# The second score pass of dilated attention as two 64-row tiles of TensorE

## What was changed

The second pass keeps only hi of q times lo of k, which leaves out lo of q times lo of k. It contracts over 64 rows. The lower 512 keys use rows 0 to 63 of the array and the upper 512 keys rows 64 to 127, each into its own PSUM bank. For that, a second copy of hi of q (qh) is loaded on partitions 64 to 127, and lo of k (kl) is loaded with the lower keys on partitions 0 to 63 and the upper keys on 64 to 127. A head's operands come in 14 loads where there were 8, with the same bytes. One value buffer moves to another place in SBUF. The order of the matmuls within a tile becomes: both halves of the first pass, then both halves of the second. Mixer B's scores are as before.

```diff
-OPS_A, OPS_B = 8, 4
+OPS_A, OPS_B = 14, 4
...
-        q2 = [place(f"q2{i}", [P, S], F32R, R_C + 12 * i) for i in range(2)]
-        k2 = [place(f"k2{i}", [P, 2, S], F32R, R_C + 4 + 12 * i) for i in range(2)]
-        v2_a = [place(f"v2a{i}", [P, NT, P], F32R, R_C + 24 + 4 * i) for i in range(2)]
+        q2 = [place(f"q2{i}", [P, S], F32R, R_C + 14 * i) for i in range(2)]
+        k2 = [place(f"k2{i}", [P, S], F32R, R_C + 4 + 14 * i) for i in range(2)]
+        kl = [place(f"kl{i}", [P, HALF], F32R, R_C + 8 + 14 * i) for i in range(2)]
+        qh = [place(f"qh{i}", [P, S], F32R, R_C + 10 + 14 * i) for i in range(2)]
+        v2_a = [place(f"v2a{i}", [P, NT, P], F32R, (R_C + 28, R_X + 16)[i]) for i in range(2)]
...
                             sp.dma_start(q2[e][to].bitcast(F32), d_qa[a, r, rows, :]).then_inc(s_opa[e], 16)
-                            sp.dma_start(k2[e][to].bitcast(F32),
-                                         d_ka[:, r, rows, :].rearrange("a p n -> p a n")).then_inc(s_opa[e], 16)
+                            sp.dma_start(k2[e][to].bitcast(F32), d_ka[0, r, rows, :]).then_inc(s_opa[e], 16)
+                            sp.dma_start(kl[e][to].bitcast(F32),
+                                         d_ka[1, r, rows, a * HALF:(a + 1) * HALF]).then_inc(s_opa[e], 16)
+                    for r in range(2):
+                        to = slice(HA + r * 32, HA + (r + 1) * 32)
+                        sp.dma_start(qh[e][to].bitcast(F32), d_qa[0, r, rows, :]).then_inc(s_opa[e], 16)
...
-                def passes_a(e, q, k):
-                    return [(q2[e][:, q], k2[e][:, 0, k]), (q2[e][:, q], k2[e][:, 1, k])]
+                def scores_a(e, q, dst):
+                    for half in range(2):
+                        k = slice(half * HALF, (half + 1) * HALF)
+                        pe.matmul(dst[:, k], q2[e][:, q], k2[e][:, k], start=True, stop=False)
+                    pe.matmul(dst[:, 0:HALF], q2[e][0:HA, q], kl[e][0:HA, :], start=False, stop=True)
+                    return pe.matmul(dst[:, HALF:S], qh[e][HA:P, q], kl[e][HA:P, :], start=False, stop=True)
...
                 def scores(mixer, e, t):
                     q = slice(t * P, (t + 1) * P)
-                    for half in range(2):
-                        k = slice(half * 512, half * 512 + 512)
-                        mm = product(pair[t % 2][:, k], mixer[0](e, q, k))
-                    mm.then_inc(s_sc, 1)
+                    mixer[0](e, q, pair[t % 2][:]).then_inc(s_sc, 1)
```

More of the change, by code:

```diff
@@ L569, in _, with scores_b @@
                 end(pe)
-                def passes_a(e, q, k):
-                    return [(q2[e][:, q], k2[e][:, 0, k]), (q2[e][:, q], k2[e][:, 1, k])]
+                def scores_a(e, q, dst):
[4 more added lines that the diff above has]
+                    return pe.matmul(dst[:, HALF:S], qh[e][HA:P, q], kl[e][HA:P, :], start=False, stop=True)
+                def scores_b(e, q, dst):
+                    for half in range(2):
+                        k = slice(half * HALF, (half + 1) * HALF)
+                        mm = product(dst[:, k], passes_b(e, q, k))
+                    return mm
                 def passes_b(e, q, k):
@@ L583, in operands_b @@
                     pe.wait_ge(s_opb[e], s * (16 * (HEADS // 2 * OPS_B + 1)) + (h + 1) * (16 * OPS_B) + 16)
-                mixer_a = (passes_a, v2_a, operands_a, s_va)
-                mixer_b = (passes_b, v2_b, operands_b, s_vb)
+                mixer_a = (scores_a, v2_a, operands_a, s_va)
+                mixer_b = (scores_b, v2_b, operands_b, s_vb)
                 def scores(mixer, e, t):
                     q = slice(t * P, (t + 1) * P)
-                    for half in range(2):
-                        k = slice(half * 512, half * 512 + 512)
-                        mm = product(pair[t % 2][:, k], mixer[0](e, q, k))
-                    mm.then_inc(s_sc, 1)
+                    mixer[0](e, q, pair[t % 2][:]).then_inc(s_sc, 1)
                 def pv(mixer, e, n, h, g, half):
```

## The program it belongs to

```python
sc = jnp.einsum('nbqhd,nbkhd->nbhqk', qb, kb, preferred_element_type=jnp.float32) * (hd ** -0.5)
...
p = jnp.exp(sc - m)
den = jnp.sum(p, axis=-1)
o = jnp.einsum('nbhqk,nbkhd->nbqhd', p, vb.astype(jnp.float32))
```

## Where the time went without the edit

| what | value |
|---|---|
| median of 3 runs | 3003.54 us (3003.3 to 3003.59) |
| span of the profiled execution, first to last instruction | 2999.1 us |
| TensorE busy | 2916.8 us (97%) |
| VectorE busy | 1767.3 us (59%) |
| ScalarE busy | 1236.1 us (41%) |
| TensorE's share of the chain that ended last | 89% |
| mean granted TensorE clock | 0.992 of full speed |

### Its profile

The page is one execution under the profiler, slowest core; times in us unless marked ns, Lnnn a source line. Parts: engine busy times, 40 slices in busy tenths (PEclk is TensorE's granted clock), DMA queues, the critical chain, the costliest instruction groups (busy, mean ns, idle before and its releaser), DMA issues.

```text
span 2999.1 us, 44433 instructions
## 1 busy us (share of the span) xinstructions
PE 2916.8 (97%) x16032; PEld 2529.7 (84%) x16032; DVE 1767.3 (59%) x2376; ACT 1236.1 (41%) x2021; POOL 0.2 (0%) x4
## 2 busy tenths in 40 slices
PE   7899999999999999999988999999999999999998
PEld 7688999989888888888776889999898888888887
DVE  6546887773545445444565478877735454444456
ACT  5316876672422222222353168766724212222223
POOL 0000000000000000000000000000000000000000
PEclk9999999999999999999999999999999999999999
DMA  4765324311211111112147663333112111111122
GB/s 153 265 193 155 88 61 115 72 44 36 57 50 59 46 42 49 49 43 70 64 154 252 189 155 84 85 90 73 43 36 64 52 53 42 42 49 49 49 63 77
DMA packets 221014, 255.89 MB, mean 85 GB/s; under 512 B 21984, under 2 KB 171360, under 8 KB 220896
## 3 DMA queue, kind: packets, MB, share of 16 engines
q1 hardware_dynamic: 167712, 199.28, 23.6%
q10 hardware_dynamic: 53184, 55.06, 5.4%
HBM read 190.86 MB, written 63.44 MB: 85 GB/s over the span
## 4 chain that ended last, share of the span: by engine, by line
PE 89%; DVE 3%; ACT 3%; issue 3%; DMA 1%; ACTq 1%; DVEq 0%; SPq 0%
PE pair L450 71%; PE pair L630 7%; PE pair L606 4%; PE pair L608 4%; PE pair L618 2%; DMA wst<-in_w_in 1%; PE pair L455 1%; ACTq L888 1%; DVE x L1442 0%; ACT junk L787 0%; ACT at_hi L796 0%; DVE at_lo L1133 0%; DVE wv_lo L1153 0%; ACT wv_hi L812 0%; ACT slot L900 0%
## 5 line engine op out<-in xcount | busy, mean ns | idle before, releaser
L450 PE MATMUL pair<-at_hi,wu_hi 128*128 128x512 f32 x1408 | 549.6, 390 | 5.8 <-DVE at_lo L1133 5.2
L450 PE MATMUL pair<-at_hi,wu_lo 128*128 128x512 f32 x1408 | 549.0, 390 | 0.0
L450 PE MATMUL pair<-at_lo,wu_hi 128*128 128x512 f32 x1408 | 548.9, 390 | 0.0
L1297 DVE TENSOR_TENSOR pt_lo<-pair,pt_hi 128x512 fp32r<-128x512 f32 x512 | 329.8, 686 | 157.0 <-ACT pt_hi L955 156.8
L955 ACT CAST pt_hi<-pair 128x512 fp32r<-128x512 f32 x512 | 275.7, 590 | 165.8 <-PE pair L630 157.9
L450 PEld LDWEIGHTS pair<-at_hi,wu_hi 128*128 128x128 f32 x1408 | 265.1, 188 | 62.2 <-DVE at_lo L1133 5.7
L1442 DVE TENSOR_TENSOR x<-pair,x 128x1024 f32<-128x1024 f32 x176 | 215.1, 1223 | 167.2 <-PE pair L450 167.2
L450 PEld LDWEIGHTS pair<-at_lo,wu_hi 128*128 128x128 f32 x1408 | 265.1, 188 | 55.0
L450 PEld LDWEIGHTS pair<-at_hi,wu_lo 128*128 128x128 f32 x1408 | 265.0, 188 | 55.0
L945 ACT ACTIVATE prob<-pair,mx 128x1024 f32<-128x1024 f32 x256 | 289.5, 1131 | 0.4 <-issue 0.4
L450 PE MATMUL pair<-wd_hi,h_hi 128*128 128x512 f32 x704 | 274.3, 390 | 1.2 <-DVE x L1442 1.2
(11 more groups left out here) (160 smaller groups left out, 5213.1 us busy)
## 6 DMA issues: line engine op xcount, KB each, us to landing
ust<-in_w_up SPq DMA_DIRECT2D x88, 512.0 KB, 3.8
ust<-in_w_down SPq DMA_DIRECT2D x44, 512.0 KB, 4.3
k<-d_ka SPq DMA_DIRECT2D x64, 256.0 KB, 5.4
wst<-in_w_in SPq DMA_DIRECT2D x15, 1024.0 KB, 5.4
xt<-in_x_seqs SPq DMA_DIRECT2D x18, 512.0 KB, 3.8
d_qn<-slot ACTq DMA_DIRECT2D x16, 512.0 KB, 5.3
d_kn<-slot ACTq DMA_DIRECT2D x16, 512.0 KB, 5.9
d_vb<-slot ACTq DMA_DIRECT2D x16, 512.0 KB, 6.1
```

The source lines that it names most:

```text
L450: mm = pe.matmul(dst, lhs, rhs, start=(i == 0), stop=(i == n - 1))
L1297: dve.tensor_tensor(pt_lo[t // 2 % 2][dst], bank(4 + hb).rearrange("p (k n) -> p k n", k=4), pt_hi[t // 2 % 2][dst].bitcast(F32), ALU.subt ...
```

## Timing with the edit

Change in run time: +0.84%.

The changed kernel took 3028.39 us (median of 4 runs, 3027.53 to 3029.95), against 3003.57 us for the kernel before: 24.8 us longer, a ratio of 1.0084 with a 95% interval of 1.007 to 1.0099.

What follows compares the result with a forecast made beforehand. It took TensorE as the bound where the change acts. Over 128 steps, 0.36 us for two shape changes less 0.235 us saved gave +16 us; it predicted 3018 us, range 2974 to 3041 us.

Steps and rivals of the forecast that it cites:

- TensorE is the bound where the change acts: In mixer A, TensorE is busy for all of 40.00 us, against VectorE's 34.63 and ScalarE's 31.77 us.
- Two 64-row tiles side by side save one stream of 0.235 us: In each mixer A step, overlapping 64-row tiles remove one stream of about 0.235 us, 30 us over 128 steps.
- Each change of shape exposes part of a matmul's tail and the weight load that otherwise hides: Twice a mixer A step, at 128 to 64 rows and back; likeliest about 0.18 us for each change.
- The full tail of 0.17 us with the load: Full-price case at each shape change: 0.17 us tail plus 0.10 us weight load, 0.54 us a step, +39 us.
- The sum: Likeliest case over 128 steps: two changes cost 0.36 us a step against 0.235 saved, +16 us.
- The six more loads cost nothing: A head's six more loads carry the same bytes and have 23 us to land; counted as nothing.
- The other side: Array takes both shapes without running empty and halves overlap: about 2976 us; faster by over 0.2% was given 0.40.
- VectorE, at 94%: With the stream saved in mixer A, VectorE would be 94% busy, making the gain a little less than 30 us.

Runs made afterwards that it cites:

- kernels with two and with four changes of shape a step: Changed kernel with its 64-row pass cut into 256-column pairs and a 128-row 256-column matmul added: ahead of both pairs 3037.40 us, between them 3088.52 us.

## Looking back

### Why the prediction was right

The kernel became 24.8 us slower because TensorE, which is the bound in mixer A, changes from 128-row to 64-row matmuls and back in every step. The two changes cost 0.40 us, and the overlap that they allow saves 0.235 us. With the same loads, places and order but the second pass at 128 rows, the kernel took 3001.37 us, as before the change; with the same matmuls in an order that changes shape four times a step instead of twice, 3088.52 against 3037.40 us.

- **"TensorE is the bound where the change acts"** held. Over 40 us of mixer A it was busy for 40.00 us before and after, while VectorE went from 34.63 to 32.76 us. A step went from 2.97 to 3.14 us. Over 128 steps that is 0.17 x 128 = 22 us of the 24.8.
- **"Two 64-row tiles side by side save one stream of 0.235 us"** held. Both start within 0.01 us of each other, and with both on rows 0 to 63, one after the other, a step took 0.22 us more and the kernel 3057.44 us. The Trainium skill, page "TensorE: Matmul & The Clock Gate", section "Measured speedup vs the span model", counts about 4 ns of issue overhead for each further tile of a pack; the trace, with 3 to 4 ns between the two starts of a pair, agrees.
- **"Each change of shape exposes part of a matmul's tail and the weight load that otherwise hides"** held, and its size was put at 0.18 us. It measured 0.20: 0.17 us lost a step plus 0.235 saved is 0.40 for two changes, and two more changes in each step took it from 3.26 to 3.64 us, 0.385 us. The trace shows the price in two parts, and that they are tail and load is read from the ends that the profile shows. In a stream the next matmul starts about 0.17 us before the end shown of the one ahead; at a change of shape it starts 0.07 us before it (the 64-row matmul at 401.30, the end shown of the one ahead at 400.66 + 0.71), so 0.10 us of the tail shows. The first matmul of the new shape lasts 0.50 us where the next lasts 0.39 to 0.40, so 0.10 us of weight load shows too. The full tail of 0.17 us with the load, 0.27 us for each change, would have given +39 us and was too much. The Trainium skill, page "TensorEngine Tiling (Array Packing)", section "Key Properties", says that changing the tiling mode, and not just the tile, drains TensorE; the trace agrees, with 0.20 us for a change and none between two pairs of the same shape.
- **The sum came out low: +16 us against +24.8.** The term that was too small is the price of a change of shape. The 0.18 us was picked between nothing and 0.27 without a row for it; 0.02 us more, twice a step, over 128 steps is 5 us. So it is luck in part that the forecast came near, and a slower kernel was given 0.48 against 0.40 for a faster one. The forecast of 3018 us is also 1.5 us under its own sum, 3003.5 + 16 = 3019.5.
- **About 3 of the 24.8 us lie outside the steady steps,** and the prediction had no term for them. In the profiled executions mixer A, from its first score matmul to the first of mixer B, went from 185.98 to 197.16 us in sequence one and from 185.98 to 198.08 us in sequence two. That is 23.3 us in all, so 1 to 2 us lie at its start, where the granted clock was 0.81 in sequence one and had been 1.00. What is left lies outside mixer A and was not traced to a cause. In the kernels with two and with four changes of shape a step nothing is left over: their steps give 37 and 86 us more than the kernel before, and they took 35.1 and 86.2 us more. So this remainder is no part of the price of a change.
- **"The six more loads cost nothing"** held: with them and 128-row matmuls the ratio to the kernel before was 0.9998 (0.9988 to 1.0008).
- **The other side, 2976 us if the array takes both shapes without running empty,** needed the changes of shape to be free. They weren't: two more of them in each step took the kernel from 3037.40 to 3088.52 us. That VectorE, at 94%, would then have held the gain back was never reached and is not tested.

### What to carry to other kernels

Splitting the array into row tiles pays by how much is done on each visit, since entering and leaving it costs about 0.40 us here: one pair of 512-column matmuls saves 0.235 us and loses. By these numbers a visit needs two such pairs at least (0.47 us) to gain anything; no run here tried that. Look for the cost in the distance between starts on the timeline, since TensorE's busy share stays at 100% in mixer A while it starts fewer matmuls. To price it beforehand, take the tail and the exposed first weight load from a matmul behind a wait in the trace that you have; here that gave 0.27 us as an upper bound for a change that measured 0.20.

### What the runs showed of the hardware that was not expected

A matmul over fewer than 128 rows does not always pay for a change of shape. In mixer B the scores contract over 96 rows and stand among 128-row matmuls. The timeline of TensorE there, in the kernel before:

```profile
499.63 0.62 PE L450 MATMUL pair<-kb,qb 96*128 96x512 f32 x2
500.08 0.28 PE L606 MATMUL pair<-pt_hi,v2b 128*128 128x256 f32 x1
500.20 0.28 PE L608 MATMUL pair<-pt_lo,v2b 128*128 128x256 f32 x1
...
501.83 1.62 PE L450 MATMUL pair<-kb,qb 96*128 96x512 f32 x6
503.30 0.56 PE L618 MATMUL pair<-stk,ot 128*128 128x64 f32 x4
```

Six of these matmuls take 503.30 - 501.83 = 1.47 us, 0.245 us each, and the first 128-row matmul behind them keeps the next one waiting for 0.12 us, the pace of a stream. Behind 64-row matmuls it was 0.22 us.

The granted clock at the start of mixer A does not follow the 64-row matmuls. Over 8 us there in sequence one it was 1.00 before the change and 0.81 after, that is, part of that time at 1.2 instead of 2.4 GHz; TensorE was busy for 5.50 and 5.46 us and in both had just waited 2.2 us for ScalarE. But the kernel with two changes of shape, which has 64-row matmuls too, had 1.00 there:

```profile
244.00:252.00 8.00, 5.98 (x42) 4.24 (x42) 5.55 (x10) 6.32 (x11) 0.00 (x0) 1.00 0.81 257
```

And with the second pass at 128 rows it was 0.79 at the start of mixer A in sequence two (first line), where the kernel before had 1.00 (second line):

```profile
1738.00:1746.00 8.00, 5.80 (x22) 4.40 (x21) 4.79 (x8) 4.61 (x8) 0.00 (x0) 0.79 0.77 244
1738.00:1746.00 8.00, 5.31 (x25) 3.67 (x26) 5.13 (x9) 5.95 (x10) 0.00 (x0) 1.00 0.67 206
```

With one profiled execution of each kernel, what decides it stays open.
